# The pieces of the next head's projection, dealt out more evenly over the slots of a head

## The edit

The table that gives each of the 32 pieces its slot is replaced. Before, slots 0 to 12 held two pieces each (slot 9 three) and slots 13, 15, 17, 19 and 21 one each. After, slots 0 to 9 hold two each and slots 10 to 21 one each. So one piece fewer lies in each of slots 9, 10, 11 and 12, and one more in each of 14, 16, 18 and 20. The last piece stays in slot 21, the one before it moves from slot 19 to 20. The places of the weight preparation bound to pieces 20, 24 and 28 move from slots 9, 11 and 15 to slots 10, 14 and 18.

```diff
-FILL_SLOTS = [s for s in range(13) for _ in range(3 if s == 9 else 2)] + [11 + 2 * lv for lv in range(1, LEVELS)]
+FILL_SLOTS = [s for s in range(10) for _ in range(2)] + list(range(10, 22))
```

## The program it belongs to

```
n = rmsnorm(x, norm_mix_g);  proj = n @ w_in             # x: 512 x 2048
qkv = silu(conv5(proj[q, k, v]))                         # 8 heads of 128
q, k = l2norm(q) * d**-0.5, l2norm(k)
# gated delta rule, chunks of 64, forward and backward:
m = tril_strict((k * beta) @ k.T * decay)
t_mat = inverse(I + m)
u = t_mat @ (v * beta);  w = t_mat @ (k * beta * exp(g))
scan over chunks: v_new = u - w @ state; o = ...; state = state * gl + k_dec.T @ v_new
# then: gated rmsnorm, window attention (8 heads), w_out, cross attention into 256 rows
# of memory, SwiGLU with d_ff 5632, a final rmsnorm
```

## The kernel as it stood

| | |
|---|---|
| time, median of 3 runs | 1215.01 us (1213.48 to 1219.41) |
| the profiled execution | 1208.98 us, span 1207.2 us |
| spans of the cores | 1195.4 to 1207.2 us |
| PE busy | 1037.1 us (86%) |
| DVE busy | 833.7 us (69%) |
| ACT busy | 638.0 us (53%) |
| POOL busy | 149.8 us (12%) |
| chain that ended last | PE 45%, DVE 19%, DMA 14%, ACT 13%, issue 8% |

### Profiler output for the unedited kernel

How to read it: one execution, slowest core, us unless ns; L and a number is a source line. 1 busy time by engine, 2 the same in 40 slices (tenths; PEclk the granted TensorE clock), 3 DMA queues, 4 the chain that set the end, 5 groups by cost and what they waited for, 6 DMA issues and landing times.

```text
span 1207.2 us, 15477 instructions; the slowest of 8 cores (1195.4 to 1207.2 us)
## 1 busy us (share of the span) xinstructions
PE 1037.1 (86%) x5906; PEld 840.2 (70%) x5906; DVE 833.7 (69%) x1144; ACT 638.0 (53%) x901; POOL 149.8 (12%) x131
## 2 busy tenths in 40 slices
PE   5889799989999997788999887889888888878886
PEld 4889798989898986677987744555555545555463
DVE  5753656566564747686575587579887788867867
ACT  5532233242424243556234576578776667766766
POOL 4412122121312120303080000000000000000000
PEclk9969899999999998897999899799998899988988
DMA  9322121121212114876225599889999999999992
GB/s 286 113 67 65 40 67 53 53 57 49 79 40 80 49 36 114 272 229 206 96 100 144 152 338 321 288 264 328 328 334 333 329 334 331 328 335 329 331 337 92
DMA packets 64713, 233.24 MB, mean 193 GB/s; under 512 B 7232, under 2 KB 7488, under 8 KB 63296
## 3 DMA queue, kind: packets, MB, share of 16 engines
q1 hardware_dynamic: 64640, 232.25, 59.6%
HBM read 231.70 MB, written 0.52 MB: 192 GB/s over the span
## 4 chain that ended last, share of the span: by engine, by line
PE 45%; DVE 19%; DMA 14%; ACT 13%; issue 8%; POOL 1%; ACTq 0%; SPq 0%; DVEq 0%; POOLq 0%
DVE w_lo L494 8%; ACT w_hi L487 6%; DMA w_more<-w_g 5%; PE ps L504 5%; DMA w_raw<-w_g 4%; PE ps L512 4%; PE ps L505 4%; PE ps L513 4%; PE ps L515 4%; PE ps L651 3%; PE ps L652 3%; PE ps L645 3%; PE ps L1402 3%; DMA w_more<-w_qm 2%; DVE kT L953 2%
## 5 line engine op out<-in xcount | busy, mean ns | idle before, releaser
L494 DVE TENSOR_TENSOR w_lo<-w_raw,w_hi 128x1024 fp32r<-128x1024 f32 (+1 forms) x242 | 286.6, 1197 | 126.9 <-ACT w_hi L487 125.2
L487 ACT ACTIVATE w_hi<-w_raw 128x1024 fp32r<-128x1024 f32 (+1 forms) x256 | 255.0, 1002 | 122.7 <-PE ps L542 47.3
L494 DVE TENSOR_TENSOR w_lo<-w_more,w_hi 128x1024 fp32r<-128x1024 f32 x176 | 210.9, 1223 | 30.9 <-ACT w_hi L487 29.7
L487 ACT ACTIVATE w_hi<-w_more 128x1024 fp32r<-128x1024 f32 x176 | 184.8, 1058 | 48.1 <-PE ps L505 25.6
L504 PE MATMUL ps<-w_hi,np 128*128 128x512 f32 x368 | 173.0, 470 | 24.8 <-DVE w_lo L494 21.5
L512 PE MATMUL ps<-xhl,w_hi 128*128 128x272 f32 x512 | 156.9, 324 | 23.5 <-DVE w_lo L494 19.2
L505 PE MATMUL ps<-w_lo,np 128*128 128x512 f32 x368 | 154.5, 420 | 0.0
L504 PEld LDWEIGHTS ps<-w_hi,np 128*128 128x128 f32 x368 | 76.1, 207 | 95.3 <-DVE w_lo L494 70.1
L513 PE MATMUL ps<-xhl,w_hi 128*128 128x272 f32 x512 | 142.3, 296 | 0.0
L512 PEld LDWEIGHTS ps<-xhl,w_hi 128*128 128x128 f32 x512 | 101.3, 198 | 24.4 <-issue 19.7
L515 PE MATMUL ps<-xhl,w_lo 128*128 128x272 f32 x512 | 109.3, 296 | 0.0
(11 more groups left out here) (323 smaller groups left out, 1885.4 us busy)
## 6 DMA issues: line engine op xcount, KB each, us to landing
w_more<-w_g SPq DMA_DIRECT2D x54, 512.0 KB, 16.4
w_more<-w_down SPq DMA_DIRECT2D x52, 512.0 KB, 15.5
w_raw<-w_dn SPq DMA_DIRECT2D x64, 384.0 KB, 3.1
w_more<-w_up SPq DMA_DIRECT2D x46, 512.0 KB, 18.4
w_raw<-w_up SPq DMA_DIRECT2D x42, 512.0 KB, 17.9
w_raw<-w_down SPq DMA_DIRECT2D x36, 512.0 KB, 15.4
w_raw<-w_g SPq DMA_DIRECT2D x34, 512.0 KB, 16.6
w_raw<-w_z SPq DMA_DIRECT2D x16, 512.0 KB, 9.3
```

Of the source, the lines that this page charges most:

```text
L487: act.activation(w_hi[:, n % R_W, 0:wide(n)], raw_tile(n), ACT.Copy).then_inc(S("hi_done"), 1)
L494: engine.tensor_tensor(w_lo[:, n % R_W, 0:wide(n)], raw_tile(n), w_hi[:, n % R_W, 0:wide(n)].bitcast(F32), ALU.subtract).then_inc(lo_done( ...
```

## Forecast, written ahead of the run

TensorE was taken as the limit where pieces are added, less so where removed. 3.5 us moved, 1.3 gained, 0.4 covered: 1.7 us per head, 12 us in seven heads; 1215 + 12 = 1227, taken as 1226 us, range 1215 to 1236.

## Measured

Slower: a run takes 1.8% more time than it did.

| | |
|---|---|
| time after, median | 1238.98 us |
| ratio to before | 1.0175, 95% interval 1.0152 to 1.0198 |
| the same kernel on another chip | 1228.62 us, ratio 1.0159 (1.0135 to 1.0183) |

What follows compares the result with a forecast made beforehand.

Steps and rivals of the forecast that it cites:

- The levels of the inverse are full, so each piece put there costs its own time: Six levels of the triangular inverse: TensorE busy practically every microsecond, so four added pieces cost 3.5 us per head.
- the 0.4 us of waits: In the levels: added pieces may cover about 0.4 us of waits, leaving 1.7 us lost per head.
- half of 1.81 us: Two pieces take 1.81 us between starts at 222.00 and 223.81; one was put at about 0.88 us.
- 2.2 less 0.4: Per head: 3.5 us moved for 1.3 us gained loses 2.2 us; 0.4 us of covered waits leaves 1.7.
- the wait of 0.3 us for Yt: Near the end of a head: about 0.3 us of TensorE wait for Yt is seen.
- The piece gone from slot 9 turns into idle: Slot 10, where TensorE idles 0.98 us for normalised k and q: the missing piece adds 0.8 us of idle.
- The transposes of Z come 0.4 us earlier: After GpSimd's second Z operation, ending at 221.20: transposes started at 221.65 and can come only 0.4 us earlier.
- The first `y` product comes 1.3 us earlier: Behind the transposes, ScalarE's 0.6 us copy of T and one piece: first y product about 1.3 us before 224.03.
- The loss goes straight to the end: Later stages start when the heads are done, so the 12 us of seven heads adds fully to the total.
- strongest way to the other side: Extra pieces hide VectorE and scan waits, slots 9 to 13 lighten, heads end 1 us sooner: 1208 us; faster 0.08.

## Looking back

### Why the prediction had the direction right and the size wrong

The forecast was 12 us slower, from 1.7 us lost in each of seven heads. The measured loss is 21 us on one chip and 19 us on another (ratios 1.0175 and 1.0159). The time itself, 1238.98 us, is 13 us over the 1226 forecast; some 2 of these are the kernel before, which took 1217 us beside it and stood in the sum with 1215. The main cause is the one forecast: four pieces of projection stood where TensorE waits for a chain of other engines, and were moved to where it has next to none. The chain is sum of squares, norm, transposes, A, Z, transposes of Z, copy of T. Its parts up to A start equally far behind the table load before and after (the transposes of k 11.75 and 11.76 us, A 13.75 us), with a piece fewer in front. With the pieces moved as in the change, but the one weight preparation left in its place, a head lost 1.8 us; the whole change loses 2.4. The other 0.6 us is that preparation, which moved along with the pieces. On top of it the clock falls in some heads. Those two terms were not in the sum.

- *The levels of the inverse are full, so each piece put there costs its own time.* Right. From the first to the fifth `y` product of a head it was 16.53 us before and 19.7 us after: 3.2 us for four pieces that were put at 3.5 together. So of the 0.4 us of waits that the forecast let them cover some 0.3 were there. Three slips in the working are small: half of 1.81 us is 0.91 a piece, not 0.88, and 2.2 less 0.4 is 1.8, not 1.7; and the wait of 0.3 us for Yt near the end of a head is that of a weight load, where the products waited 0.1 us. The preparations bound to pieces 24 and 28 moved as well; no run has them alone, but these 3.2 us hold whatever they cost.
- *The piece gone from slot 9 turns into idle.* Right. TensorE starts the transposes of k 11.8 us behind the table load of the head before and after, and where it had one wait of 0.98 us ahead of them it now has waits of 0.44 and 1.08 us.
- *The transposes of Z come 0.4 us earlier.* This is the step that failed: they come 0.2 us later (17.68 and 17.86). The forecast took GpSimd's Z operations with the duration that they had before and the preparation of the weight tile at nothing. But every fourth piece also calls the split of a weight tile into a high part and a low part, w_lo, and with piece 20 VectorE's w_lo went from slot 9 to 10. There it runs beside the Z operations, takes 1.81 us instead of 0.95, stretches the second of them from 1.29 to 1.86, and `zb` stands behind it, for which TensorE now waits 1.20 us. With that preparation alone put back the transposes come at 17.27, 0.4 us earlier than before, as forecast. The diff showed the move of that preparation, and the sum gave it no price. By the Trainium skill, page "SBUF — State Buffer", section "Who interferes with whom", a VectorE instruction with two inputs in SBUF contends with a GpSimd instruction that reads SBUF, and the shared port pair is an exclusive lock. The trace agrees: w_lo reads w_raw and w_hi, is recorded from 281.20, beside the first Z operation, which takes its usual 1.28 us and ends at 282.20, and w_lo ends 0.81 us after that, at 283.01; the second Z operation, recorded from 282.28, ends 1.13 us after w_lo.
- *The first `y` product comes 1.3 us earlier.* Measured 0.7 us (20.07 to 19.33). With the pieces as in the change and that preparation alone put back into slot 9 it comes 1.3 us earlier, the head takes 56.9 us instead of 57.5, and the loss against 55.1 is 1.8 us, where 1.7 was forecast. That kernel took 1225.48 us, a ratio of 1.0115. So for the moved pieces alone the sum was right; the late preparation, put at nothing, is 0.6 us more per head, 4 us in seven heads. It costs so much because nothing covers it: in the kernel before, with only this preparation a slot later and all pieces in place, a head lost 0.2 us (ratio 1.0015), though w_lo took 1.81 us there too.
- *The clock was not in the sum.* In 12 of 40 middle heads of the changed kernel the granted clock goes to 0.5 for a little over 3 us, and such a head takes some 1.6 us more. In 11 of the 12 this comes right behind the new waits for `zb` and Z; in a stretch of 2 us with these waits TensorE is busy for 0.53 us. With five products of no use put into the wait for `zb` the clock fell there in 0 of 40 heads, and the heads are otherwise the same to 0.1 us. That the idle time is the cause is likely by this, but the two kernels were profiled on different chips, and 28 heads with the same waits kept the full clock. Page "TensorE: Matmul & The Clock Gate" of the Trainium skill says in the section "What's actually happening" that the throttled clock is the default and activity releases it; the trace agrees, as the clock returns to 1.0 while the products run on.
- *The loss goes straight to the end.* Right: from the last table load to the end it is 721.0 us before and 719.3 us after.

By the profiles: 2.4 us of seven heads are 17 us, of which late preparation is 4; the low clock adds 1.6 us in 12 of 40 middle heads, 2.4 us a core. With what the first and last heads show of it the heads take 20 us more (399.4 to 419.4), which lies between the two measured losses.

What stays open: why the clock falls behind these waits in some heads and not in others; how the low clock is shared out in the first head, where it also lies in other places and in the kernel before too; and whether the kernel with the filled wait would keep its clock on the chips on which the changed one was run. The times alone don't prove the clock's part either: the kernel with the idle time filled had 1.0138 (1.0102 to 1.0174), which overlaps the change's 1.0175 (1.0152 to 1.0198) and 1.0159 (1.0135 to 1.0183); the count of longer heads carries it.

Another explanation, that the last pieces cost because they stand next to the reads of keys and values at the end of the head, does not hold. With pieces moved from slots 9 and 10 to 14 and 16 only, so that the last ones stand as before, a head lost 2.1 us, the late preparation included; with pieces moved from slots 11 and 12 to 18 and 20 it lost 1.0 us.

The forecast's strongest way to the other side, that more even pieces would hide waits of VectorE and the scan, came to 0.3 to 0.4 us a head in the levels, far less than the 3.2 us that they cost there; that they cover waits at all is so, but few waits are there.

### What to carry to other kernels

Filler work belongs beside a chain of other engines, not beside steps that already fill the engine, however bare their slots look: count the engine's idle time in the slots, not the pieces. When an item of a shared event list is moved, price everything that hangs on it on every engine, and look at what will then run beside it. Idle stretches of some 1.5 us in all, close together, were followed here by a lower clock in part of the heads, so look for that cost too.

### What the runs showed of the hardware that was not expected

- w_lo on VectorE (128x768, two inputs in SBUF) and GpSimd's Z operations (128x512) slow each other where they overlap: w_lo takes 1.81 us instead of 0.95, the second Z operation 1.86 to 1.89 us instead of 1.26 to 1.29, while the first keeps its 1.28 us. In the changed kernel this was so in 39 of 40 heads, and it was so in the kernel with only the preparation moved.
- The granted clock fell in 11 of 40 heads behind waits of 1.20 and 0.38 us close together. At that place it fell in none of 40 where the 1.20 us were filled with products, in none of 40 where there was a single wait of 1.17 us, and in none of 40 where the waits were 0.35 and 0.38 us; these three were profiled on another chip.
- A second place is 12 us behind the table load, behind waits of 0.44 to 0.46 and 1.08 us. In the four kernels that have both waits it fell there in 8 of 160 heads (1, 2, 1 and 4); in the three that have only the second, of 0.98 us, in none of 120.
